# Expert rows added to their sum inside the loop: an MoE encoder layer with accumulating scatters in place of a gather at the end

## The chip, the cores and the metric

The kernel runs on one core of one Trainium2 chip. The metric is the device time of one execution in microseconds (us), the median of several runs. TensorE (PE) does the matrix products, VectorE (DVE) and ScalarE (ACT) the elementwise work and the copies out of PSUM (the accumulator memory, eight banks), GpSimd (POOL) elementwise work and the indirect DMAs, SyncE (SP) issues most of the other DMAs. SBUF is the on-chip memory of 128 partitions; "DRAM" below is the memory outside of it.

## The reference

One encoder layer on 1024 tokens of width 1024: a mixer (sliding-window attention beside gated linear attention), and then a mixture of experts in which each token goes to 4 of 32 experts. Each expert has three 1024 x 1024 matrices. The part that the change touches is the second half:

```python
h = rms_norm(x, norm2_g[l]) * (1.0 + sc2) + sh2
x = x + g2 * routed_experts(h, ...)

# routed_experts
logits = (xt @ w_router + b_router).astype(jnp.float32)
top_vals, top_idx = lax.top_k(logits, TOP_K)            # 4 of 32
top_w = jax.nn.softmax(top_vals, axis=-1)
...                                                     # tokens sorted by expert
def expert_block(args):
    tok, e = args
    xb = xt[tok]
    g = xb @ w_gate[e] + b_gate[e]
    u = xb @ w_up[e] + b_up[e]
    g = jnp.minimum(g, SWIGLU_LIMIT)
    u = jnp.clip(u, -SWIGLU_LIMIT, SWIGLU_LIMIT)
    act = g * jax.nn.sigmoid(SWIGLU_ALPHA * g) * (u + 1.0)
    return act @ w_down[e] + b_down[e]
...
y = jnp.zeros((T, D)).at[slot_tok].add(yb.reshape(P, D) * slot_w[:, None])
```

So each token's output is the sum of four expert rows, each times its softmax weight. All of it is float32.

## The kernel before, in words

The program is written out engine by engine: each engine has its own instruction list in the order of the code (`_(sp)`, `_(pool)`, `_(act)`, `_(dve)`, `_(pe)`), and semaphores join them (`wait_ge` before, `.then_inc` behind an instruction). There is no scheduler; the order of the code is the order of the work on each engine. Every DMA queue belongs to the engine that issues it. A DMA raises its semaphore by 16 when it has landed.

The work has three parts.

*Mixer and router.* The mixer works through 8 tiles of 128 tokens. The router stage follows, again by tiles: the output projection (`project_out`, L1889), the residual x1 (stored to `x1_dram`), the norm (GpSimd's `r2_pow`, L650 and L651, takes the power; VectorE's `norm_out` scales), the normed rows stored to `h2_dram` by SP (`store_c`, L525), the router's logits (TensorE's `router(t)` to bank gb), the choice of 4 experts (VectorE's `choose`), the rank of each token among those of its expert (TensorE's `rank(t)` to bank s_b, VectorE's `slots_of_tile`). From the rank comes a slot: expert e has CAP = 192 slots of its own, and rows past these go to up to MAXOV = 21 further blocks. GpSimd's `place(t)` scatters the token numbers into a table in DRAM, `slot_dram`, by four indirect DMAs a tile (L668). There is one tile of indices, `now_i`: VectorE waits at L1432 until the scatter of the tile before has landed. `now_token` holds the numbers that are scattered. SP's loads for tile t+2 (`load_c`, x_res at L493) are queued behind the stores of tile t.

The table is first cleared by GpSimd: `zero_i` is set (L655), stored in two DMAs (L658, L659), and their landing waited for. All this stands ahead of `r2_pow(0)` in GpSimd's list.

*The 32 expert blocks.* A block is one expert with at most 192 rows: 128 main rows, and 64 more, which are computed only if the expert has over 128 (a "heavy" block; others are "light"). The weights of an expert come in 12 chunks of 1 MB (`raw`), four each of gate, up and down. TensorE takes each product in three passes: ScalarE rounds a chunk to its high part (`high_part`, L940, `w_hi`), and VectorE or GpSimd subtracts to get the low part (`low_part`, `w_lo`; VectorE L1530, GpSimd L702 for four chunks a block, of which the last three are chunks 9, 10 and 11). Chunk 11 is the last of the down projection, so TensorE's last products of a block wait for GpSimd's last low part. GpSimd also reads the next block's list of tokens (`load_ids`, L686 and L687, to `slot_ids`) and gathers its rows of h (`gather`: L694 to `x_got`, 128 rows, L696 to `rest_io`, 64 rows).

The output rows of block b come out of PSUM early in block b+1. ScalarE copies the main rows to `y_out` (`take_y`, L997) and the lower half of the 64 further rows to `fold_down` (`copy_down`, L966); VectorE adds the upper half to it (`take_rest`, L1606, into `rest_io`). ScalarE's queue then stores them into `rows_dram` (`store_rows`, two plain DMAs, 512 and 256 KB).

*The last stage.* When all rows are stored, GpSimd gathers for every token its four rows (`fetch`, L736, 32 indirect DMAs of 128 rows, four `rows` buffers), VectorE multiplies each by its weight and adds up (`combine`, 32 instructions), multiplies by the gate g2 and adds the residual (L1682, 16 instructions). SP loads x1 and stores the result (`residuals`, L574), tile by tile.

## Time and profile before

| | |
|---|---|
| median of 3 runs | 2470.93 us (2467.8 to 2471.13) |
| the profiled execution's own time | 2471.23 us |
| span in the profile, first to last instruction | 2469.5 us |
| mean granted TensorE clock | 0.941 |
| DMA | 547.28 MB, mean 222 GB/s |
| stages | mixer and router to about 788 us, expert blocks to about 2379 us, last stage to 2469.5 us |

How to read the profile: the page gives for each engine its busy time, for groups of instructions the busy time, the mean of one and the idle time just before them with what ended it. In the rows below "L702" is a line of the kernel, "w_lo<-raw,w_hi" is out and in by the program's names (buffer numbers left out), "[4.41 <-ACT w_hi L940]" says that the engine had idled for 4.41 us and that ScalarE's instruction on w_hi of L940 ended it. Where a row says "x3", three like instructions stand in one. The view of windows gives, for a stretch of the span, what each engine did, in this order: length of the stretch, then busy us and count of PE, PE's weight loads, DVE, ACT and POOL, then the granted clock, the DMA share (1 is all 16 DMA engines busy) and GB/s. TensorE's clock is given as a share of the full 2.4 GHz, so that 0.5 is 1.2 GHz.

### The profile page before, as it was taken

The numbers are of one execution on the slowest core, as the hardware profiler recorded it, in microseconds if no ns is written. First come the engines' busy times: TensorE is split into PE (matmuls) and PEld (weight loads), VectorE is DVE, ScalarE is ACT, GpSimd is POOL, SyncE is SP. The second block draws the span as 40 slices with busy tenths as digits, with TensorE's granted clock in tenths as the row PEclk, the third lists the DMA queues.
The fourth block names the chain that finished last, engine by engine and source line by source line (L and its number), as shares of the span: only waits on it lengthen the run. The fifth ranks groups of instructions, "written<-read, shape, count | busy, mean of one in ns | idle before, by whom it ended". The sixth has DMA issues, their size and how long they took to land.

```text
span 2469.5 us, 31476 instructions
## 1 busy us (share of the span) xinstructions
PE 2191.2 (89%) x9872; PEld 1639.3 (66%) x9873; DVE 1578.3 (64%) x1876; ACT 1203.9 (49%) x1490; POOL 965.7 (39%) x419
## 2 busy tenths in 40 slices
PE   6599999997984999999999999999999999999950
PEld 2356666664543787788788877887778787877840
DVE  1056666655446565687688766875657685756866
ACT  0022222222012564587588745874557575755830
POOL 0311111100124443375376633662335463533754
PEclk9799999997995999999999999999999999999985
DMA  9201111113364586699799966996669796967948
GB/s 349 72 9 52 51 51 51 42 43 139 129 200 151 198 296 213 231 368 334 254 371 374 359 212 219 369 350 210 214 211 319 257 360 216 320 205 245 370 150 300
DMA packets 254056, 547.28 MB, mean 222 GB/s; under 512 B 17100, under 2 KB 17532, under 8 KB 252872
## 3 DMA queue, kind: packets, MB, share of 16 engines
q1 hardware_dynamic: 231656, 478.89, 55.7%
q0 software_dynamic: 15200, 42.83, 5.5%
q10 hardware_dynamic: 7168, 25.17, 2.6%
q8 instruction: 15, 0.25, 0.0%
q14 instruction: 17, 0.14, 0.0%
HBM read 504.84 MB, written 42.00 MB: 221 GB/s over the span
## 4 chain that ended last, share of the span: by engine, by line
PE 72%; DVE 14%; DMA 5%; issue 4%; POOL 2%; ACT 2%; SPq 0%; DVEq 0%; POOLq 0%; ACTq 0%
PE pj L2090 14%; PE pj L2092 13%; PE pj L2091 13%; PE pj L1727 6%; DVE w_lo L1530 5%; PE pj L2083 2%; DMA rows<-rows_dram,slot_main 2%; PE gb L2095 2%; PE gb L2096 2%; PE sa L2096 2%; PE sa L2095 2%; PE pj L1889 2%; DMA slot_dram<-now_token,now_i 1%; PE pj L1707 1%; PE pj L1734 1%
## 5 line engine op out<-in xcount | busy, mean ns | idle before, releaser
L702 POOL TENSOR_TENSOR w_lo<-raw,w_hi 128x2048 fp32r<-128x2048 f32 x128 | 643.7, 5040 | 593.3 <-ACT w_hi L940 593.3
L940 ACT CAST w_hi<-raw 128x2048 fp32r<-128x2048 f32 x384 | 720.6, 1911 | 1.5
L1530 DVE TENSOR_TENSOR w_lo<-raw,w_hi 128x2048 fp32r<-128x2048 f32 x256 | 632.8, 2522 | 3.6 <-ACT w_hi L940 1.8
L2090 PE MATMUL pj<-w_hi,xT 128*128 128x512 f32 x1024 | 406.2, 397 | 0.0
L2092 PE MATMUL pj<-w_lo,xT 128*128 128x512 f32 x1024 | 403.0, 394 | 0.0
L2091 PE MATMUL pj<-w_hi,xT 128*128 128x512 f32 x1024 | 402.5, 393 | 0.0
L2090 PEld LDWEIGHTS pj<-w_hi,xT 128*128 128x128 f32 x1024 | 194.8, 190 | 47.2 <-issue 6.2
L2092 PEld LDWEIGHTS pj<-w_lo,xT 128*128 128x128 f32 x1024 | 194.1, 190 | 41.2
L2091 PEld LDWEIGHTS pj<-w_hi,xT 128*128 128x128 f32 x1024 | 194.2, 190 | 39.9
L2090 PE MATMUL pj<-w_hi,actT 128*128 128x512 f32 x512 | 203.3, 397 | 14.4 <-DVE actT L1599 10.1
L1727 PE MATMUL pj<-w_in_sb,hT 128*128 128x512 f32 (+1 forms) x512 | 210.3, 563 | 0.9 <-DVE hT L1143 0.9
L2091 PE MATMUL pj<-w_hi,actT 128*128 128x512 f32 x512 | 199.7, 390 | 0.0
L2092 PE MATMUL pj<-w_lo,actT 128*128 128x512 f32 x512 | 199.6, 390 | 0.0
L1727 PEld LDWEIGHTS pj<-w_in_sb,hT 128*128 128x128 f32 x512 | 98.8, 198 | 94.0 <-issue 87.1
L990 ACT CAST actT<-tr 128x512 fp32r<-128x512 f32 x64 | 37.6, 587 | 205.9 <-PE tr L2030 204.8
L694 POOL DMA_INDIRECT x_got<-h_dram,slot_ids x33 | 50.4, 1527 | 210.5 <-PE gb L2021 133.7
L2090 PEld LDWEIGHTS pj<-w_hi,actT 128*128 128x128 f32 x512 | 96.1, 188 | 40.6 <-DVE actT L1599 14.6
L960 ACT CAST fold<-gb 64x512 fp32r<-64x512 f32 x64 | 37.3, 583 | 166.4 <-PE gb L2096 113.6
L2083 PE MATMUL pj<-bias_hl,sel 128*128 128x512 f32 x192 | 82.3, 428 | 38.3 <-DVE sg_sb L1575 34.0
L1553 DVE TENSOR_TENSOR sg_sb<-pj,sg_sb 128x512 f32<-128x512 f32 x64 | 44.3, 692 | 110.1 <-ACT sg_sb L972 109.7
L2092 PEld LDWEIGHTS pj<-w_lo,actT 128*128 128x128 f32 x512 | 96.1, 188 | 20.7
L2091 PEld LDWEIGHTS pj<-w_hi,actT 128*128 128x128 f32 x512 | 96.2, 188 | 19.2
(332 smaller groups left out, 3554.4 us busy)
## 6 DMA issues: line engine op xcount, KB each, us to landing
raw<-in_w_gate SPq DMA_DIRECT2D x128, 1024.0 KB, 7.2
raw<-in_w_up SPq DMA_DIRECT2D x128, 1024.0 KB, 7.3
raw<-in_w_down SPq DMA_DIRECT2D x128, 1024.0 KB, 5.2
rows_dram<-y_out ACTq DMA_DIRECT2D x32, 512.0 KB, 6.9
ada_late<-in_w_ada SPq DMA_DIRECT2D x7, 2048.0 KB
ada<-in_w_ada SPq DMA_DIRECT2D x5, 2048.0 KB
w_in_sb<-in_w_in SPq DMA_DIRECT2D x1, 9280.0 KB, 29.0
rows_dram<-rest_io ACTq DMA_DIRECT2D x32, 256.0 KB, 7.2
```

What stands on the lines that cost most here:

```text
L694: nc.gpsimd.indirect_dma_start(x_got[:], None, h2_dram, bass.IndirectOffsetOnAxis(slot_ids[:, 0:1], 0)).then_inc(x_gathered, 16)
L702: nc.gpsimd.tensor_tensor(w_lo[ci][:], raw[ci][:], w_hi[ci % NHI][:].bitcast(F32), ALU.subtract).then_inc(lo_pool, 1)
L940: nc.scalar.copy(w_hi[ci % NHI][:], raw[ci][:]).then_inc(hi_ready, 1)
L1530: nc.vector.tensor_tensor(w_lo[ci][:], raw[ci][:], w_hi[ci % NHI][:].bitcast(F32), ALU.subtract).then_inc(lo_dve, 1)
L1727: ins = nc.tensor.matmul(bank, hT[:, k, :], w_in[:, k, col:col + width], start=(k == 0), stop=(k == KT - 1))
L1889: ins = nc.tensor.matmul(bank[:], y_in[s][:, k, :], w_o[:, k, half * 512:(half + 1) * 512], start=(k == 0), stop=(k == KT - 1))
L2083: nc.tensor.matmul(main[:], sel[:, blk, 0:P], bias_hl[:, which, :], start=True, stop=False)
L2090: nc.tensor.matmul(main[:], moved[:, k, 0, :], hi, start=False, stop=False)
L2091: nc.tensor.matmul(main[:], moved[:, k, 1, :], hi, start=False, stop=False)
L2092: ins = nc.tensor.matmul(main[:], moved[:, k, 0, :], lo, start=False, stop=end)
L2095: nc.tensor.matmul(rest[:], both, hi, start=False, stop=False)
L2096: ins = nc.tensor.matmul(rest[:], both, lo, start=False, stop=end)
```

## The change

The sum over the four experts of a token is no longer made at the end from gathered rows. Each block's rows are multiplied by their weights as they are copied out of PSUM, and two indirect DMAs that add to their target scatter them onto `sum_dram`, one row of 4 KB per token. What it does, part by part:

- `slot_dram` has two words an entry, token and weight (`entry`, filled by `choose`). Slots that no token takes point to rows 1024 to 1215 of `sum_dram` and `h2_dram` (so-called pad rows), with weight 0. The table is longer (14464 entries and not 10880), since rows past an expert's 192 now have a dump entry each.
- `now_i` and `entry` have room for each tile: VectorE's wait for the scatter of the tile before is gone. GpSimd's `place(t-2)` stands where `place(t-3)` stood. The loops of VectorE and ScalarE over the tiles are written out for the last two tiles, and the last tile's `router` and `rank` use banks of their own (sa and pj2), so that `router(7)` goes ahead of `rank(6)`.
- GpSimd sets `zero_i` and `blank` (64 partitions x 1024 zeros), copies the pad numbers into `zero_i`, stores the table, fills `sum_dram` (1216 rows) and the 192 pad rows of `h2_dram` with zeros, and waits for all three before `r2_pow(0)`.
- In the loop the list is read by three DMAs into `ids_next`, copied to `ids_now` and a block later to `ids_out` (the 64 further entries are held twice, in partitions 0 to 63 and 64 to 127). ScalarE's `take_y` and `copy_down` and VectorE's `take_rest` multiply by the weight in `ids_out`; `take_rest` now writes to `fold_down`. `take_y` and `copy_down` wait for `rows_added`, the landing of the adds of the block before, and so does the copy to `ids_out`.
- GpSimd's `add_rows(b - 1)`, the two adding scatters, stands between its second and its third low part of block b. `store_rows` is gone from ScalarE.
- At the end SP loads x1 in four DMAs of 1 MB while the last block runs, waits for the last adds, and loads the sums in four DMAs of 1 MB; VectorE does 16 instructions (times g2, plus x1), and SP stores eight tiles.

```diff
@@ constants and tiles
-TABLE = LOOKED_UP + P * TOPK
+TABLE = LOOKED_UP + T * TOPK
-        slot_dram = nc.dram_tensor("slot_dram", [TABLE, 1], I32, kind="Internal").ap()
-        rows_dram = nc.dram_tensor("rows_dram", [SLOTS, D], F32, kind="Internal").ap()
+        slot_dram = nc.dram_tensor("slot_dram", [TABLE, 2], I32, kind="Internal").ap()
+        sum_dram = nc.dram_tensor("sum_dram", [T + CAP, D], F32, kind="Internal").ap()
+        blank = sb(start_d, "blank", [CH, D])
...
@@ _(sp), the end
+            sp.wait_ge(chunk_done, last * NCH + NHI)
+            for i in range(NT // 2):
+                sp.dma_start(res[i][:], pair(x1_dram, i)).then_inc(res_loaded, 16)
+            sp.wait_ge(rows_added, n_blocks * 32)
+            for i in range(NT // 2):
+                sp.dma_start(sums[i][:], pair(sum_dram, i)).then_inc(sums_loaded[i], 16)
+            for t in range(NT):
+                sp.wait_ge(added, 2 * t + 2)
+                sp.dma_start(out[0][t * P:(t + 1) * P, :], res[t // 2][:, t % 2, :]).then_inc(out_stored, 16)
...
@@ _(pool)
-            pool.dma_start(table[0:CH, :], zero_i[0:CH, :]).then_inc(table_cleared, 16)
-            pool.dma_start(table[CH:, :], zero_i[CH:, :]).then_inc(table_written, 16)
+            pool.dma_start(slot_dram.rearrange("(p n) a -> p (n a)", p=P),
+                           zero_i[:].rearrange("p n a -> p (n a)")).then_inc(table_cleared, 16)
+            pool.dma_start(sum_dram.rearrange("(p n) d -> p n d", p=CH),
+                           blank[:].unsqueeze(1).broadcast_to([CH, (T + CAP) // CH, D])).then_inc(table_cleared, 16)
+            pool.dma_start(h2_dram[T:, :].rearrange("(p n) d -> p n d", p=CH),
+                           blank[:].unsqueeze(1).broadcast_to([CH, CAP // CH, D])).then_inc(table_cleared, 16)
+            pool.wait_ge(table_cleared, 16 * 3)
...
+            def ids_to_out(b):
+                pool.wait_ge(ids_moved, b * 2 + 1)
+                if not (isinstance(b, int) and b == 0):
+                    pool.wait_ge(rows_added, b * 32)
+                nc.gpsimd.tensor_copy(ids_out[:], ids_now[:]).then_inc(ids_moved, 1)
+            def add_rows(b):
+                pool.wait_ge(ids_moved, b * 2 + 2)
+                pool.wait_ge(y_main, b * 2 + 2)
+                pool.wait_ge(y_rest, b * 2 + 2)
+                nc.gpsimd.indirect_dma_start(sum_dram, bass.IndirectOffsetOnAxis(ids_out[:, 0, 0:1], 0), y_out[:], None,
+                                             compute_op=ALU.add).then_inc(rows_added, 16)
+                nc.gpsimd.indirect_dma_start(sum_dram, bass.IndirectOffsetOnAxis(ids_out[0:CAP2, 1, 0:1], 0),
+                                             fold_down[0:CAP2].rearrange("p a n -> p (a n)"), None,
+                                             compute_op=ALU.add).then_inc(rows_added, 16)
+            def block_of(b):
+                ids_to_out(b - 1)
+                ids_to_now(b)
+                next_rows(b)
+                low_part(b, POOL_CHUNKS[0])
+                low_part(b, POOL_CHUNKS[1])
+                add_rows(b - 1)
+                low_part(b, POOL_CHUNKS[2])
+                low_part(b, POOL_CHUNKS[3])
...
@@ _(act)
-                wait(act, rows_stored, b * 32)
-                nc.scalar.copy(y_out[:, blk * WCOLS:(blk + 1) * WCOLS], (pj1, pj2)[blk][:]).then_inc(y_main, 1)
+                wait(act, rows_added, b * 32)
+                act.wait_ge(ids_moved, b * 2 + 2)
+                nc.scalar.activation(y_out[:, blk * WCOLS:(blk + 1) * WCOLS], (pj1, pj2)[blk][:], ACT.Copy,
+                                     scale=ids_out[:, 0, 1:2].bitcast(F32)).then_inc(y_main, 1)
-                if before is not None:
-                    store_rows(before)
...
@@ _(dve)
-                dve.wait_ge(table_written, t * 16 * TOPK + 16)
-                nc.vector.tensor_copy(now_i[:], now_slot[:]).then_inc(slots_now, 1)
+                nc.vector.tensor_copy(now_i[:, bass.ds(t, 1), :].rearrange("p a k -> p (a k)"),
+                                      now_slot[:]).then_inc(slots_now, 1)
+            for t in range(NT):
+                if t % 2 == 0:
+                    dve.wait_ge(sums_loaded[t // 2], 16)
+                part, kept = sums[t // 2][:, t % 2, :], res[t // 2][:, t % 2, :]
+                nc.vector.tensor_tensor(part, part, g2, ALU.mult).then_inc(added, 1)
+                dve.wait_ge(added, 2 * t + 1)
+                nc.vector.tensor_tensor(kept, kept, part, ALU.add).then_inc(added, 1)
...
@@ _(pe), the last tiles
             router(NT - 2)
             transpose_h2(NT - 1, 1)
+            router(NT - 1)
             rank(NT - 2)
-            router(NT - 1)
             rank(NT - 1)
```

How the instructions stand on GpSimd shows the two places at which the change adds to its list. First the router stage, where the table is cleared (zero_i is the cleared table's source, ss the norm's sum of squares, ro the mixer's output norm). Before:

```order
L631 TENSOR_TENSOR ro<-ro,const 128x4
L655 MEMSET zero_i 128x85
L658 DMA slot_dram<-zero_i 64x85
L659 DMA slot_dram<-zero_i 64x85
L650 TENSOR_SCALAR ss<-ss 128x1
L651 TENSOR_TENSOR ss<-ss,const 128x1
```

After the change (blank is the tile of zeros; h_dram is the name under which h2_dram is recorded):

```order
L616 TENSOR_TENSOR ro<-ro,const 128x4
L640 MEMSET zero_i 128x226
L641 MEMSET blank 64x1024
L643 CAST zero_i<-const 128x113
L645 DMA slot_dram<-zero_i 128x226
L647 DMA sum_dram<-blank 1216x1x1024
L649 DMA h_dram<-blank 192x1x1024
L635 TENSOR_SCALAR ss<-ss 128x1
L636 TENSOR_TENSOR ss<-ss,const 128x1
```

A second memset, a cast and two fills of 1216 and 192 rows stand between the mixer's last power and the first instruction on ss, which is `r2_pow(0)`; the two rows on slot_dram have become one.

Second, the body of the loop over the blocks on GpSimd (w_lo is a low part, x_got and rest_io are the gathered rows of the next block). Before:

```order
L694 DMA x_got<-h_dram,slot_ids 128x1024
L696 DMA rest_io<-h_dram,slot_ids 64x1024
L701 ISA
L702 TENSOR_TENSOR w_lo<-raw,w_hi 128x2048
L701 REGISTER_ALU
L702 TENSOR_TENSOR w_lo<-raw,w_hi 128x2048
L701 REGISTER_ALU
L702 TENSOR_TENSOR w_lo<-raw,w_hi 128x2048
L701 REGISTER_ALU
L702 TENSOR_TENSOR w_lo<-raw,w_hi 128x2048
```

After the change (ids_next, ids_now and ids_out are the list tiles, sum_dram is the target of the adding scatters; the entries ahead of these are the copies to ids_out and ids_now and the three list reads):

```order
L687 DMA rest_io<-h_dram,ids_next 64x1024
L692 ISA
L693 TENSOR_TENSOR w_lo<-raw,w_hi 128x2048
L692 REGISTER_ALU
L693 TENSOR_TENSOR w_lo<-raw,w_hi 128x2048
L726 REGISTER_ALU
L730 DMA sum_dram<-y_out,ids_out 1216x1024
L732 DMA sum_dram<-fold_down,ids_out 1216x1024
L692 REGISTER_ALU
L693 TENSOR_TENSOR w_lo<-raw,w_hi 128x2048
L692 REGISTER_ALU
L693 TENSOR_TENSOR w_lo<-raw,w_hi 128x2048
```

The four low parts stood with nothing but a register step between them; now the two scatters to sum_dram stand between the second and the third, and so ahead of the low parts of chunks 10 and 11. The scatters carry block b-1's rows.

## Rows read from the trace of the kernel before

**Rows 1.** The page: busy time and share of each engine.

```profile
PE 2191.2 (89%) x9872; PEld 1639.3 (66%) x9873; DVE 1578.3 (64%) x1876; ACT 1203.9 (49%) x1490; POOL 965.7 (39%) x419
```

**Rows 2.** Light and heavy block: us; busy by engine; clock, DMA share, GB/s.

```profile
1362.45:1399.98 37.53, 37.00 (x176) 30.33 (x175) 33.34 (x34) 32.34 (x33) 25.29 (x9) 1.00 1.05 377
1696.95:1762.69 65.74, 62.79 (x290) 50.27 (x289) 37.92 (x35) 32.61 (x33) 22.78 (x9) 1.00 0.65 215
```

**Rows 3.** PE on L2085, which counts the blocks with overflow rows.

```profile
L2085 PE MATMUL gb<-bias_hl,sel x26: 389/389/628, 793.2 to 2232.6; 128*128 128x512 f32 x26
```

**Rows 4.** GpSimd in a light block: start, us, instruction, idle before and releaser.

```profile
1331.08 1.63 POOL L694 DMA_INDIRECT x_got<-h_dram,slot_ids  x1 [4.96 <-DMA slot_ids<-slot_dram]
1333.02 1.81 POOL L696 DMA_INDIRECT rest_io<-h_dram,slot_ids  x1 [0.30 <-issue]
1337.70 4.64 POOL L702 TENSOR_TENSOR w_lo<-raw,w_hi 128x2048 fp32r<-128x2048 f32 x1 [2.87 <-ACT w_hi L940]
1346.76 15.75 POOL L702 TENSOR_TENSOR w_lo<-raw,w_hi 128x2048 fp32r<-128x2048 f32 x3 [4.41 <-ACT w_hi L940]
```

**Rows 5.** PE in that block: the first product of chunk 11.

```profile
1363.91 0.39 PE L2090 MATMUL pj<-w_hi,actT 128*128 128x512 f32 x1
```

**Rows 6.** ScalarE early in the next block.

```profile
1367.23 0.60 ACT L997 COPY y_out<-pj 128x512 f32<-128x512 f32 x1
...
1372.63 0.58 ACT L960 CAST fold<-gb 64x512 fp32r<-64x512 f32 x1 [1.27 <-PE pj L2092]
```

**Rows 7.** GpSimd by line: count, busy us, mean ns of one.

```profile
L694 POOL DMA_INDIRECT x_got<-h_dram,slot_ids x33 | 50.4, 1527 | 210.5 <-PE gb L2021 133.7 <-DMA slot_ids<-slot_dram 73.9 <-issue 2.9
```

**Rows 8.** DMA issue in that light block: size, median us to landing.

```profile
rest_io<-h_dram,slot_ids POOLq DMA_INDIRECT x1, 8.8
```

**Rows 9.** All engines at the first tiles of the router stage.

```profile
607.04 0.17 POOL L655 MEMSET zero_i<- 128x85 int32 x1
...
613.85 0.19 POOL L650 TENSOR_SCALAR ss<-ss 128x1 f32<-128x1 f32 x1 [4.93 <-ACT h L913]
...
617.30 0.34 SPq L525 DMA_DIRECT2D h_dram<-h  x1
...
620.68 0.35 SPq L493 DMA_DIRECT2D x_res<-in_x  x1
...
627.44 1.02 PE L1889 MATMUL pj<-w_o,y_in 128*128 128x512 f32 x2
```

**Rows 10.** DMA issues of that stretch: KB each, us to landing.

```profile
x_res<-in_x SPq DMA_DIRECT2D x2, 512.0 KB, 4.5
```

**Rows 11.** Last store pair: mostly 128 partitions first, then 64 alone.

```profile
2382.50:2383.00 0.50, 0.00 (x0) 0.00 (x0) 0.00 (x0) 0.00 (x0) 0.00 (x0) 1.00 1.03 385
2383.50:2384.00 0.50, 0.00 (x0) 0.00 (x0) 0.00 (x0) 0.00 (x0) 0.00 (x0) 0.51 0.84 188
```

**Rows 12.** Router stage: one early tile, then four late tiles together.

```profile
644.39:661.25 16.86, 16.86 (x62) 9.17 (x61) 9.62 (x27) 1.92 (x5) 0.73 (x2) 1.00 0.34 125
661.28:738.84 77.56, 69.69 (x238) 36.69 (x237) 35.70 (x100) 7.68 (x20) 22.49 (x24) 0.97 0.57 186
```

**Rows 13.** Waits in the router stage: total us, times, longest.

```profile
DVE now_token L1432 <- DMA slot_dram<-now_token,now_i: 35.1, 7, 8.3
```

**Rows 14.** GpSimd at the first list read.

```profile
771.27 0.60 POOL L686 DMA_DIRECT2D slot_ids<-slot_dram  x1 [1.45 <-DMA slot_dram<-now_token,now_i]
```

**Rows 15.** TensorE's restart at the first block.

```profile
792.61:797.61 5.00, 5.00 (x14) 3.98 (x15) 3.93 (x2) 2.83 (x2) 2.13 (x2) 0.63 0.25 73
```

**Rows 16.** All engines at the end: last row, first gather, last store.

```profile
2380.01 0.68 DVE L1606 TENSOR_TENSOR rest_io<-s_b,fold_down 64x512 f32<-64x512 f32 x1 [1.25 <-ACT fold_down L966]
...
2386.24 0.97 POOL L736 DMA_INDIRECT rows<-rows_dram,slot_main  x1 [11.11 <-issue]
...
2466.39 0.34 SPq L574 DMA_DIRECT2D out<-res  x1
```

**Rows 17.** VectorE by line in the last stage.

```profile
L1682 DVE TENSOR_TENSOR res<-res,acc 128x1024 f32<-128x1024 f32 x8 | 9.8, 1225 | 0.3
```

More of the change, by code:

```diff
@@ L590, in _ @@
-            with sp.Else():
-                residuals(out[0], 0)
-                for s in range(2):
-                    sp.wait_ge(c_stored[s], 16 * (NT + NT // 2))
+            n_blocks = sp.value_load(blocks[0:1, 0:1], min_val=NE, max_val=NE + MAXOV)
+            last = sp.value_load(blocks[0:1, 2:3], min_val=NE - 1, max_val=NE + MAXOV - 1)
+            pair = lambda d, i: d[2 * i * P:2 * (i + 1) * P, :].rearrange("(a p) d -> p a d", p=P)
+            sp.wait_ge(chunk_done, last * NCH + NHI)
@@ L719, in _, with next_rows @@
+            def next_rows(b):
+                pool.wait_ge(ids_moved, b * 2 + 1)
+                apart(pool)
                 load_ids(b + 1)
                 gather(b + 1)
[L721 to L729 removed]
```

277 lines of the change are left out of this document (109 added, 168 removed).

## The prediction, made before the changed kernel was run

> **What bounds the kernel now.** I read the page first. TensorE is busy for 2191.2 of 2469.5 us, 89% of the span [rows 1], so time can be won only where TensorE idles, and whatever makes it wait costs in full. Then I read windows. The span has three parts: mixer and router up to about 788 us, the 32 expert blocks up to 2379 us, and the last stage, 90 us in which TensorE does nothing. I looked next at two single blocks. A heavy block (with overflow rows) takes 65.74 us. A light one takes 37.53 us, with TensorE busy for 37.00 and a DMA share of 1.05: both are full at once, and ScalarE is busy for 32.34 us besides [rows 2]. The second group of products is issued twice to bank gb in every heavy block, and its first instruction appears 26 times: 13 heavy blocks, 19 light ones [rows 3]. The light ones decide what the loop costs, because in heavy ones every other engine has slack.
>
> **The loop, GpSimd.** The two plain stores leave ScalarE's queue and two adding scatters come into GpSimd's, between the second and the third of its four low parts. Queued behind them are the low parts of chunks 10 and 11, and TensorE waits for those. In a light block the last three low parts run back to back, from 1346.76 to 1362.51 [rows 4]; TensorE starts chunk 11 at 1363.91 [rows 5]. That leaves 1.40 us. What do two scatters take on GpSimd? The trace has no adding scatter. From below the nearest row is an undisturbed gather, 0.97 us [rows 16], with the gap of 0.30 behind each [rows 4]: 2.54 us for two. From above it is the mean of all gathers in the loop, 1.53 us [rows 7], which VectorE's work on the same memory has lengthened: 3.65 for two. At that place of the block VectorE works mostly on PSUM, so I take 2.9, nearer the lower end. GpSimd is then 2.9 − 1.40 = 1.5 us late for chunk 11 of every light block. This isn't recovered: the chain closes over TensorE. From its chunk 1 on ScalarE works through without idling until the high part of chunk 9, then come the GpSimd parts, then chunk 11 and the next block's chunks 0 and 1, which end the wait at 1372.63 [rows 6]. So 19 × 1.5 = **+28.5 us**, between 19 × 1.14 = 22 and 19 × 2.25 = 43. Something smaller than nothing has no place here, nothing leaves GpSimd; zero would need low parts that become quicker in their new place.
>
> **Things hidden in the loop.** Two copies of the index tile (GpSimd's smallest operation, 0.19 us [rows 9]) and a third list read (0.60 [rows 14]) fall where GpSimd idles for 2.87 and 4.41 us [rows 4]. If those 7.3 us were used up, they would cost 1.3 us per light block. The two stores taken from ScalarE were issued by its queue beside its running work: nothing. The scaling by the weight sits in copies that exist already: nothing. In a heavy block the low parts are far from due: nothing for the scatters either.
>
> **The router stage, cost.** GpSimd now fills sum_dram (1216 rows of 4 KB, 4.98 MB) and the pad rows of h2_dram (0.79 MB) from a tile of 64 partitions, and waits for their landing before its first r2_pow. Before, it cleared a small table from 607.04 on and did r2_pow(0) at 613.85 [rows 9]. Queued behind the wait: r2_pow(0), for it VectorE's norm_out(0), for that the store of h2, and behind that SP's loads for tile 2. The rate: while 128 partitions are stored, 385 GB/s at a share of 1.03; when only 64 are left, 188 at 0.84, so 224 at a full share [rows 11]. 5.77 MB at 224 are 25.7 us. With 4 us for two memsets, a cast and the issues, 2 us for two tile stores that run beside it, and 1 us for the landing, the wait ends at 639.7, and r2_pow(0) is 25.9 us late. From there to tile 2's data: h2 stored at 617.30, the load issued at 620.68, landed 4.5 us later [rows 9, 10], at 625.2; the projection of tile 2 began at 627.44, so 2.2 us of the delay are hidden: **+23.7 us**. TensorE comes back from idling at its lower clock; a restart shows 0.63 over 5 us [rows 15]: **+1.9 us**. At the rate of 128 partitions (374 at full share) the fill would take 15.4 us and the first term would be 13.4. At 188 it would be 29.
>
> The Trainium skill, "SBUF — State Buffer", section on Door 1, the DMA port swizzle, says that partitions 0 to 63 reach only 8 of 16 ports, with 196 GB/s measured at 1 MiB. By that figure the fill would take 29.4 us, 3.7 more than mine. The row agrees in kind: half the partitions, a little over half the rate.
>
> **The router stage, gain.** VectorE waited 35.1 us in 7 pieces for the scatter of the tile before, since there was one index buffer [rows 13]. With a buffer per tile this goes. What is late next is TensorE: an early tile that it fills takes 16.86 us, the four late ones 77.56 together, 19.39 each [rows 12]: 4 × 2.53 = **−10.1 us**. Behind the last tile, three more such waits stand in the chain to the first list read; the one shown is 1.45 [rows 14]: **−4.4 us** (bounds 0 and, by the mean wait, 15). The third list read: **+0.6**.
>
> **The last stage.** 32 gathers, 32 multiply-adds and 16 further steps become 4 loads of 1 MB of sums and 16 steps; x1 is loaded in the last block, which loads no weights. The last row is ready at 2380.7 [rows 16]. Two scatters issue until 2383.2 and land at about 2386.2, as late as the store pair did. The first sums land 5 us later (512 KB took 4.5 [rows 10]). Then 16 steps at 1.225 [rows 17] with a little between them, 20 us: 2411.3. The last store: 2469.5 − 2466.39 = 3.1 [rows 16], end at 2414.5. **−55 us** (−50 to −57). The later three loads come in well inside the 5 us that VectorE needs for a pair.
>
> **Sum.** 23.7 + 1.9 − 10.1 − 4.4 + 0.6 + 28.5 − 55 = −14.8. The profiled execution took 2471.23 us, 0.3 more than the median 2470.93, which is nothing at this accuracy. **Forecast: 2456 us.** One measurement can tell some 0.2% from no change, 5 us.
>
> **Rivals.**
> *The adds land late (slower).* ScalarE's take_y and copy_down reuse y_out and fold_down, and GpSimd's copy to ids_out its tile, only when the adds of the block before have landed. In a light block the first scatter issues at 1352.0; take_y of the next is due at 1367.23, plus the 1.5 of above, plus ScalarE's idle 1.27 [rows 6], less 0.2 for the copy. So the pair has 17.8 us from first issue to last landing; beyond that each us costs TensorE one in each light block. The gather pair takes 1.95 + 8.8 = 10.7 [rows 4, 8]. If reading what is added to doubles the time, it is 1.95 + 17.6 = 19.6: 1.8 over, 18 times, +32 us: 2488. For it: queues are full in light blocks (share 1.05). Against it: the adds write from SBUF, and that period is now 1.5 us longer. It decides from 17.8 us on. The same doubling lets the weights' loads fall behind only by about 1 us per block.
>
> The Trainium skill, "Collectives: The Full Stack", section on the bandwidth ceiling and the fold count, says that an adding transfer reads two sources for each write on the same ring and so halves the rate. That is the doubling; no row of this trace can show it.
>
> *The scatters cost GpSimd the upper end.* 3.65 for the pair and 0.3 for a low part that runs beside VectorE: 2.55 × 19 = 48, total +5: 2476.
> *The scatters cost the loop nothing,* because TensorE or ScalarE sets another order of waits than I read: 2428. Against it: there is no idle time between the three low parts.
> *The fill is as fast as 128 partitions.* 2446; it is inside the forecast's own range.
>
> **How the numbers follow.** Forecast as worked out, 0.50, with its own range 2440 to 2472; late adds 0.20; the dear scatters 0.12; the free loop 0.12; something else 0.06, more likely slow. The range runs from 2426 to 2500. Faster than 2466: 0.43 + 0.12 + 0.02 from the cases, and some of the dear ones: 0.58. Within 5 us: 0.12. Slower: 0.30.
>
> **What would show it.** In the new profile: GpSimd's wait for the fill up to about 640 and r2_pow(0) right behind it; TensorE idle from 627 to about 651; late tiles at 17 us; light blocks of 39.0 us in which TensorE waits for GpSimd's w_lo once, before chunk 11; heavy ones unchanged; from the last product to the end 35 us and not 90. Wrong would be: light blocks of 37.5 (the scatters are free), or over 40 with ScalarE waiting at take_y for the adding DMA (they land late), or a fill that ends by 629.

## The result, and the profile after

| | before | after |
|---|---|---|
| median | 2469.72 us (2467.8 to 2471.13, 4 runs) | 2505.89 us (2504.27 to 2509.47, 4 runs) |
| ratio | | 1.0148, 95% interval 1.0132 to 1.0164 |
| the profiled execution, its span | 2471.23, 2469.5 us | 2504.27, 2502.6 us |

The change makes the kernel 36 us slower; the forecast was 2456, with a range up to 2500. The page of the changed kernel, against [rows 1] and [rows 7] (the two scatters are the two rows on sum_dram):

```profile
span 2502.6 us, 31520 instructions
...
PE 2212.7 (88%) x9872; PEld 1648.0 (66%) x9873; DVE 1620.2 (65%) x1829; ACT 1221.0 (49%) x1490; POOL 1111.3 (44%) x551
...
L1540 DVE TENSOR_TENSOR w_lo<-raw,w_hi 128x2048 fp32r<-128x2048 f32 x256 | 716.3, 2848 | 6.3 <-ACT w_hi L968 6.3
```

From the same trace, GpSimd's new operations by line (busy us, mean ns of one, idle before):

```profile
L730 POOL DMA_INDIRECT sum_dram<-y_out,ids_out x32 | 85.3, 2665 | 10.5 <-DVE fold_down L1616 5.3 <-issue 5.2
L732 POOL DMA_INDIRECT sum_dram<-fold_down,ids_out x32 | 48.2, 1505 | 9.8 <-issue 9.8
L722 POOL COPY ids_out<-ids_now 128x4 int32<-128x4 int32 x32 | 40.4, 1263 | 0.0
L714 POOL COPY ids_now<-ids_next 128x4 int32<-128x4 int32 x32 | 28.7, 898 | 7.8 <-POOL ids_out L722 7.8
```

A row of the page hides where the time went; the stages show it. I take the first copy to y_out in each block as the block's mark. The first mark comes at 858.6 before and 871.3 after; from the first to the last mark the loop takes 1518.2 and 1591.1; from there to the end of the span it is 92.7 and 40.2. So: router stage +12.7 (forecast +11.7), last stage −52.5 (forecast −55), loop +72.9 (forecast +28.5). Those add up to the 33.1 between the spans. The loop is where the prediction went wrong, by 44 us.

Block by block the loop is uneven. Light blocks that took 37.5 us take 38.6 or 45, by turns. A heavy block of after and, a little later, two light neighbours by windows (columns as in [rows 2]):

```profile
1177.00:1242.60 65.60, 62.68 (x281) 49.92 (x280) 39.99 (x35) 32.98 (x33) 36.11 (x19) 0.97 0.72 223
1284.31:1329.70 45.39, 40.49 (x181) 32.44 (x180) 42.92 (x35) 32.77 (x33) 32.12 (x17) 0.96 0.97 310
1329.70:1368.30 38.60, 35.92 (x169) 29.15 (x169) 34.27 (x33) 32.89 (x33) 30.37 (x9) 1.00 1.05 361
```

VectorE is busy for 8.65 us more in the long one (42.92 against 34.27), for nearly the same instructions (x35, x33). Six blocks are of this kind; they are 6.8 to 8.2 us longer than before, 45.9 together. Eleven of the other light ones are 1.0 to 1.1 longer each, 11.9 together; the twelve heavy blocks between the marks are 11.6 longer in all, and the first and the last block 3.5. Here is GpSimd in the long block (start, us, instruction, idle before it and what ended it):

```profile
1281.52 2.75 POOL L722 COPY ids_out<-ids_now 128x4 int32<-128x4 int32 x1
1284.53 1.97 POOL L714 COPY ids_now<-ids_next 128x4 int32<-128x4 int32 x1 [0.25 <-POOL ids_out L722]
1287.34 0.63 POOL L675 DMA_DIRECT2D ids_next<-slot_dram  x1 [0.85 <-POOL ids_now L714]
1287.97 1.11 POOL L677 DMA_DIRECT2D ids_next<-slot_dram  x2
1294.55 1.02 POOL L685 DMA_INDIRECT x_got<-h_dram,ids_next  x1 [5.47 <-DMA ids_next<-slot_dram]
1295.88 0.93 POOL L687 DMA_INDIRECT rest_io<-h_dram,ids_next  x1 [0.30 <-issue]
1296.83 4.59 POOL L693 TENSOR_TENSOR w_lo<-raw,w_hi 128x2048 fp32r<-128x2048 f32 x1
...
1302.63 5.42 POOL L693 TENSOR_TENSOR w_lo<-raw,w_hi 128x2048 fp32r<-128x2048 f32 x1 [1.21 <-ACT w_hi L968]
```

and VectorE and TensorE meanwhile:

```profile
1297.91 14.49 DVE L1540 TENSOR_TENSOR w_lo<-raw,w_hi 128x2048 fp32r<-128x2048 f32 x3
...
1301.47 0.50 PE L2078 MATMUL pj<-w_hi,xT 128*128 128x512 f32 x1 [2.04 <-POOL w_lo L693]
1310.26 0.50 PE L2078 MATMUL pj<-w_hi,xT 128*128 128x512 f32 x1 [2.33 <-DVE w_lo L1540]
```

The reader is to see three things. The copies, 0.19 us where nothing disturbs them, take 2.75 and 1.97. Behind them comes the list read, 5.47 us of waiting for it, then the gather, and only then low part 5, with no idle time left (in [rows 4] there were 2.87). And this low part, starting at 1296.83, now lies beside VectorE's low parts 6, 7 and 8, and so does low part 9 from 1302.63 on; the three take 14.49 us. They take 6.9 in light blocks in which low part 5 is nearly over when they begin. TensorE waits twice, and behind the second wait its granted clock is 0.57 over the 4 us from 1311 on, most of it at the lower level of 1.2 GHz.

The short block behind it shows what the scatters do (GpSimd; then TensorE's first product of chunk 11 and ScalarE's next mark):

```profile
1353.53 1.64 POOL L730 DMA_INDIRECT sum_dram<-y_out,ids_out  x1 [0.17 <-issue]
1355.47 1.46 POOL L732 DMA_INDIRECT sum_dram<-fold_down,ids_out  x1 [0.30 <-issue]
1356.43 9.65 POOL L693 TENSOR_TENSOR w_lo<-raw,w_hi 128x2048 fp32r<-128x2048 f32 x2
1365.52 2.75 POOL L722 COPY ids_out<-ids_now 128x4 int32<-128x4 int32 x1
...
1366.13 0.50 PE L2078 MATMUL pj<-w_hi,actT 128*128 128x512 f32 x1 [1.47 <-POOL w_lo L693]
...
1368.30 0.69 ACT L1028 ACTIVATE y_out<-pj,ids_out 128x512 f32<-128x512 f32 x1 [0.99 <-POOL ids_out L722]
```

Its mark is at 1329.70, and that of the light block of [rows 4] at 1329.71, so the times can be held side by side. The last low part ends at 1366.08 and not at 1362.51, 3.6 us late; TensorE starts chunk 11 at 1366.13 and not at 1363.91 [rows 5], 2.2 late. The next mark is only 1.07 late, and another wait makes it so: `take_y` needs the copy to `ids_out`, which is queued behind that low part. ScalarE waits for this copy in 13 blocks, 15.7 us in all. The rest of TensorE's lateness shows behind the mark, where ScalarE's next `fold` of gb comes at 1375.00 and not at 1372.63 [rows 6], 2.4 late. So by these marks a part of what the scatters cost is counted in the block behind.

How long a low part takes alone and how long beside the other engine's, the distribution in the kernel before tells (minimum, median, maximum in ns):

```profile
L1530 DVE TENSOR_TENSOR w_lo<-raw,w_hi x256: 2276/2284/6703, 782.2 to 2359.2; 128x2048 fp32r<-128x2048 f32 x128
L702 POOL TENSOR_TENSOR w_lo<-raw,w_hi x128: 4562/4620/6653, 806.8 to 2370.5; 128x2048 fp32r<-128x2048 f32 x128
```

The longest of VectorE is 6703 − 2284 = 4419 above its median, nearly one whole instruction of GpSimd. GpSimd's longest is 2033 above, nearly one of VectorE. The two don't share; one stands still until the other is done. The Trainium skill, "SBUF — State Buffer", section "Who interferes with whom", has it so: a VectorE instruction with two inputs in SBUF and a GpSimd instruction that reads SBUF use one port pair, and the later one blocks for the whole of the other. The rows agree. For the sum this means that a low part of GpSimd that comes 1 us late doesn't cost 1 us; it can cost VectorE, and then TensorE, 4.4.

### The profile page after: what moved, and what is told of

Same layout as the page of the kernel before. It is cut to its first block, busy times and chain, and to the rows that moved or that the text cites. A ratio compares the mean times of both kernels' runs of the same rounds, so it can differ in the third digit from the quotient of the medians.

```text
span 2502.6 us, 31520 instructions
## 1 busy us (share of the span) xinstructions
PE 2212.7 (88%) x9872; PEld 1648.0 (66%) x9873; DVE 1620.2 (65%) x1829; ACT 1221.0 (49%) x1490; POOL 1111.3 (44%) x551
## 4 chain that ended last, share of the span: by engine, by line
PE 45%; issue 18%; POOL 15%; DVE 13%; DMA 5%; ACT 2%; SPq 0%; POOLq 0%; PEld 0%; DVEq 0%; PEldq 0%; ACTq 0%
POOL w_lo L693 9%; PE pj L1713 6%; DVE w_lo L1540 6%; PE pj L2078 5%; PE pj L2079 5%; PE pj L2080 5%; PE pj L1875 3%; PE gb L2083 2%; PE gb L2084 2%; DMA ids_next<-slot_dram 2%; PE sa L2084 2%; PE sa L2083 2%; DMA h_dram<-blank 1%; PE pj L1693 1%; POOL sum_dram L730 1%
## 5 line engine op out<-in xcount | busy, mean ns | idle before, releaser
L693 POOL TENSOR_TENSOR w_lo<-raw,w_hi 128x2048 fp32r<-128x2048 f32 x128 | 651.8, 5176 | 450.5 <-ACT w_hi L968 450.4
L1540 DVE TENSOR_TENSOR w_lo<-raw,w_hi 128x2048 fp32r<-128x2048 f32 x256 | 716.3, 2848 | 6.3 <-ACT w_hi L968 6.3
L2078 PE MATMUL pj<-w_hi,xT 128*128 128x512 f32 x1024 | 413.1, 403 | 23.9 <-DVE w_lo L1540 12.3
L2079 PE MATMUL pj<-w_hi,xT 128*128 128x512 f32 x1024 | 408.2, 399 | 0.0
L2078 PEld LDWEIGHTS pj<-w_hi,xT 128*128 128x128 f32 x1024 | 197.8, 193 | 77.0 <-DVE w_lo L1540 14.8
L2079 PEld LDWEIGHTS pj<-w_hi,xT 128*128 128x128 f32 x1024 | 197.5, 193 | 40.8
L1020 ACT CAST actT<-tr 128x512 fp32r<-128x512 f32 x64 | 37.5, 586 | 221.6 <-PE tr L2018 220.8
L2078 PEld LDWEIGHTS pj<-w_hi,actT 128*128 128x128 f32 x512 | 96.1, 188 | 73.0 <-DVE arT L1606 25.6
L685 POOL DMA_INDIRECT x_got<-h_dram,ids_next x33 | 48.2, 1461 | 190.7 <-PE gb L2009 108.4
```

Source lines behind the costliest of these rows:

```text
L685: nc.gpsimd.indirect_dma_start(x_got[:], None, h2_dram, bass.IndirectOffsetOnAxis(ids_next[:, 0, 0:1], 0)).then_inc(x_gathered, 16)
L693: nc.gpsimd.tensor_tensor(w_lo[ci][:], raw[ci][:], w_hi[ci % NHI][:].bitcast(F32), ALU.subtract).then_inc(lo_pool, 1)
L1540: nc.vector.tensor_tensor(w_lo[ci][:], raw[ci][:], w_hi[ci % NHI][:].bitcast(F32), ALU.subtract).then_inc(lo_dve, 1)
L2078: nc.tensor.matmul(main[:], moved[:, k, 0, :], hi, start=False, stop=False)
L2079: nc.tensor.matmul(main[:], moved[:, k, 1, :], hi, start=False, stop=False)
```

## The experiments

Each kernel ran beside the kernel before, on one chip; ratios are to that. "Loop" is the time from first to last mark, 1518.2 before and 1591.1 after.

### The fill

**e_late_wait**

```diff
-            pool.wait_ge(table_cleared, 16 * 3)
...
                 r2_pow(t)
+                if t == 2:
+                    pool.wait_ge(table_cleared, 16 * 3)
                 place(t - 2)
```

> After the change, with one edit: GpSimd waits for the landing of the three fills not before its first r2_pow but before its first place, two tiles later. Theory that the wait for the fill alone delayed the router stage (31.0 us of idling before r2_pow(0)): r2_pow(0) goes back to about 614, tile 2 no longer waits, the first block starts some 24 us earlier, and the time falls from 2506 to about 2482. Rival, that the fill's traffic itself holds the stage's loads up: r2_pow(0) early, but tiles 1 and 2 wait for x_res instead, and the gain is under 10 us: 2497 or more.

2497.69 us, ratio 1.0104 (1.0087 to 1.0120): 8 us less than after, so the rival. r2_pow(0) is at 615.7, but the stage still stalls. SP's queue and TensorE:

```profile
619.20 0.87 SPq L524 DMA_DIRECT2D h_dram<-h  x1
635.47 0.36 SPq L490 DMA_DIRECT2D y_in<-y_dram  x1
...
650.53 5.17 PE L1876 MATMUL pj<-w_o,y_in 128*128 128x512 f32 x6 [20.64 <-DMA x_res<-in_x]
```

SP waits from 619 to 635 for the stores of tile 0 to land, because the fill occupies the DMA engines (share 1.00 at 203 GB/s from 618 to 624). Taking the wait away moved it to another queue.

**e_fill128** stores the same bytes from 128 partitions.

```diff
-        blank = sb(start_d, "blank", [CH, D])
+        blank = sb(start_d, "blank", [P, D])
...
-                           blank[:].unsqueeze(1).broadcast_to([CH, (T + CAP) // CH, D])
+                           blank[:, 0:512].unsqueeze(1).broadcast_to([P, 19, 512])
```

> After the change, but the zeros are stored from 128 partitions at the old place, the same 5.77 MB. If the number of partitions sets the rate, as the last store pair of the kernel before suggests (385 and 188 GB/s), the fill lands after 15 to 17 us and not 31, and the time falls by 14 to 15 us to 2491. If the writing to DRAM sets it, the fill takes 31 us as before and the time stays at 2506 within 3.

2492.38 us, ratio 1.0089 (1.0072 to 1.0106), 13.5 less than after. The wait of r2_pow(0), of after and then of this run (us, times, longest):

```profile
POOL ss L635 <- DMA h_dram<-blank: 31.0, 1, 31.0
```

```profile
POOL ss L635 <- DMA h_dram<-blank: 17.5, 1, 17.5
```

The partitions set the rate: 5.77 MB in 31.0 us are 186 GB/s, in 17.5 they are 330. Those 31.0 stand against my 25.7 plus 1 for the landing. The 29.4 worked out in the prediction from the Trainium skill ("SBUF — State Buffer", Door 1) come nearer, and so would 30.7 us, 5.77 MB at the 188 GB/s of [rows 11].

**e_fill_early** fills in the mixer, from the tile `onehot`, which nothing uses until the router.

```diff
             norm_in(1)
+            blank = onehot[:, 0:4].rearrange("p t k e -> p (t k e)")
+            nc.gpsimd.memset(blank, 0.0).then_inc(table_zero, 1)
+            pool.wait_ge(table_zero, 1)
+            pool.dma_start(sum_dram..., blank.unsqueeze(1).broadcast_to([P, 19, 512])).then_inc(table_cleared, 16)
```

> After the change, with the zeros for sum_dram and the pad rows of h2_dram stored from 128 partitions during the first mixer tiles (the tile is that of onehot, which nothing uses until the router), and only the slot table cleared at the old place. Both theories of the fill (its wait, or its traffic beside the tile stores and loads) say that its cost goes wholly: r2_pow(0) at about 614, tile 2 at 627, first block 24 us earlier than after: 2506 - 24 = 2482. If the fill disturbs the first mixer tiles instead, those get longer by up to its 15 us.

2474.85 us, ratio 1.0016 (1.0006 to 1.0026), 31 less than after. The first mark is at 841.9: 29.4 earlier than after, and 16.6 earlier than before. So the fill cost 29.4 (forecast 23.7 + 1.9), and the rest of the router change gained 16.6 (forecast 10.1 + 4.4 − 0.6 = 13.9). The mixer isn't disturbed by over some 1 us: GpSimd sets zero_i, behind the mixer, at 607.6, against 606.5 in after and 607.0 before.

### The loop: which addition, and by what mechanism

**e_no_copies**

```diff
                 ids_to_out(b - 1)
...
-                ids_to_now(b)
                 next_rows(b)
```

> After the change, but the two copies of the list at the head of each block (ids_out, ids_now) are left out; ids_out is filled once, from the list of block 0, so every block's rows are weighted and added with block 0's list (the output is another; the work besides is the same). Theory A, the head of the block: the copies take 0.7 to 2.8 us each on GpSimd beside VectorE and stand ahead of the list read, the gather and the low part of chunk 5, so in every other light block TensorE waits for chunk 5 and its clock falls afterwards. Then the blocks of 44 to 46 us go and all light ones take 38.6: six times 6.6 less, 39 us, 2467. Theory B, the adding scatters ahead of chunks 10 and 11 do it all: within 5 us of 2506.

2487.04 us, ratio 1.0052 (1.0036 to 1.0069); loop 1571.8. Neither theory: 19 us less than after. Of the ten light blocks that took 37.5 before, six now take 39.7 to 40.0 and four 43.3 to 45.9. GpSimd's list reads, which took the place of the copies beside VectorE's work, went from 0.63 and 0.57 us each to 0.91 and 0.85.

**e_stores**

```diff
-                add_rows(b - 1)
...
+                if before is not None:
+                    store_rows(before)
                 act_high(b, 0, False)
```

> After the change, but the rows of a block go by two plain DMAs from ScalarE's queue to a buffer in DRAM, where they went before, and GpSimd issues no scatters in the loop; the copies of the list stay, and the sums read at the end are zeros. Theory A (the copies at the head alone): the 44 to 46 us blocks stay, only the 1.1 us of every light block go: about 2506 - 19 = 2487. Theory B (the scatters alone): light blocks of 37.5 again, 73 us less: 2433. If the two only decide together, because GpSimd's work of a light block no longer fits into it, the result is that of B although the copies stay.

2464.05 us, ratio 0.9967 (0.9950 to 0.9984); loop 1555.7. Again between the two. Without scatters the six blocks still take 43 us, and all the other light ones take what they took in the kernel before. So the 1.1 us by which eleven marks come late need the scatters, and the head of the block alone suffices for the long ones. Two neighbouring blocks of this run differ in little else than when low part 5 starts. First the long one (42.98 us): GpSimd's low parts 5 and 9, VectorE's low parts 6 to 8, TensorE; then the next one (37.53 us), GpSimd's low part 5 and VectorE's three:

```profile
1098.98 4.64 POOL L694 TENSOR_TENSOR w_lo<-raw,w_hi 128x2048 fp32r<-128x2048 f32 x1
...
1106.67 5.81 POOL L694 TENSOR_TENSOR w_lo<-raw,w_hi 128x2048 fp32r<-128x2048 f32 x1 [3.05 <-ACT w_hi L967]
...
1101.95 12.68 DVE L1549 TENSOR_TENSOR w_lo<-raw,w_hi 128x2048 fp32r<-128x2048 f32 x3
...
1115.95 0.49 PE L2080 MATMUL pj<-bias_hl,sel 128*128 128x512 f32 x1 [3.08 <-DVE actT L1618]
...
1140.62 4.63 POOL L694 TENSOR_TENSOR w_lo<-raw,w_hi 128x2048 fp32r<-128x2048 f32 x1 [5.05 <-ACT w_hi L967]
...
1144.94 6.86 DVE L1549 TENSOR_TENSOR w_lo<-raw,w_hi 128x2048 fp32r<-128x2048 f32 x3
```

In the first, low part 5 starts 9.3 us behind the block's mark at 1089.67 and ends 1.7 us into VectorE's three; in the second, 8.0 behind 1132.65 and ends 0.3 into them. VectorE's first then stands still for 1.4 us more, which brings its third behind the start of low part 9 at 1106.67, and there it stands still for 4.4: together the 5.8 by which 12.68 is above 6.86. So 1.3 us of lateness cost the block 5.5.

**e_copies_on_before** is the converse: the kernel before with the copies alone.

```diff
             with pool.Fori(0, n_blocks) as b:
+                nc.gpsimd.tensor_copy(ids_out[:], ids_now[:]).then_inc(ids_moved, 1)
+                pool.wait_ge(ids_moved, b * 2 + 3)
+                nc.gpsimd.tensor_copy(ids_now[:, 0:1], slot_ids[:, 0:1]).then_inc(ids_moved, 1)
+                pool.wait_ge(ids_moved, b * 2 + 4)
                 load_ids(b + 1)
```

> The kernel before with two small GpSimd copies at the head of each block, each waited for, ahead of the list read; nothing else. Theory C: the list read starts 1 to 4 us later, so does low part 5 in some light blocks, and those become 43 us as in the run without scatters, where six blocks were 5.5 us longer: up to +33 us, 2504, if the copies alone suffice. If the third list read of the change is needed too, the low part stays within its 2.9 us of slack and the time is that of before within 5 us.

2490.91 us, ratio 1.0077 (1.0060 to 1.0094); loop +19.7. The same six blocks become longer, by 2.8 to 4.3 us. Operations that I had priced at nothing cost 20 us by themselves.

**e_low5_first**

```diff
-                gather(b + 1)          # was part of next_rows(b)
...
                 low_part(b, POOL_CHUNKS[0])
+                gather(b + 1)
                 low_part(b, POOL_CHUNKS[1])
```

> After the change, with GpSimd's gather of the next block's rows moved behind the low part of chunk 5 (copies and list read stay ahead of it, the adding scatters stay between chunks 9 and 10). Theory C, the collision: nothing is wrong with the head itself, but the gather waits for the list, low part 5 is queued behind the gather, starts 1 to 2 us late and then runs beside VectorE's low parts 6, 7 and 8, which take 4.2 us each instead of 2.3; this gives the blocks of 44 to 46 us. Then low part 5 starts 8.0 us into each light block, no light block is over 39, and the time is 2506 - 39 = 2467 or a little less. Theory B', that GpSimd simply has more work than a light block holds: the same work in another order gives the same time within 8 us.

2482.58 us, ratio 1.0041 (1.0029 to 1.0052), 23 less than after and 16 more than expected. The alternation is gone, as theory C says: the ten light blocks of this kind all take 39.9, and VectorE's low parts 6 to 8 are undisturbed (6.88 us in the block at 1319.86), though low part 5 starts 9.3 us behind the mark and not 8.0. But 39.9 is 2.4 more than before, where the expectation kept the 38.6 of the short blocks of after. That is as much as showed behind the mark above, and six blocks of e_no_copies have nearly the same length. It fits a cost of the scatters of some 2.4 us for an ordinary light block, and not 1.1; no run takes the scatters alone out of e_low5_first to show it.

**e_low5_adds** puts the scatters, then the gather, behind low part 5.

```diff
                 low_part(b, POOL_CHUNKS[0])
-                low_part(b, POOL_CHUNKS[1])
                 add_rows(b - 1)
+                gather(b + 1)
+                low_part(b, POOL_CHUNKS[1])
```

> As the run with low part 5 ahead of the gather, but the order is low part 5, adding scatters, gather, low part 9, 10, 11. Theory C: the blocks of 44 to 46 us are gone as there, and the scatters are no longer ahead of chunks 10 and 11; low part 9 starts some 1.6 us late (3.6 for the scatters and 2.4 for the gather in a gap of 4.4), which costs 0 to 1 us in each light block: 2440 to 2455. If the gather now lands too late for the transposes of the next block, light blocks grow by over 2 us: above 2470.

2505.90 us, ratio 1.0133 (1.0116 to 1.0150). Light blocks take 44; the last branch of the expectation holds, TensorE waits for the gathered rows at the next transposes:

```profile
1123.79 1.09 PE L2004 MATMUL tr<-ident_sb,rest_io 64*128 64x64 f32 x8 [3.58 <-DMA rest_io<-h_dram,ids_next]
```

Heavy blocks, on the other hand, take 59.8 and 63.0 us and not 62.7 to 67.4: quicker than in the kernel before. Low part 9 started later there, in the last 1.4 us of VectorE's three: they took 6.68, and GpSimd did the waiting (5.87 for 4.62). This pointed to the same collision in the kernel before, where I had called heavy blocks slack.

**e_adds_early**

```diff
                 low_part(b, POOL_CHUNKS[0])
-                low_part(b, POOL_CHUNKS[1])
                 add_rows(b - 1)
+                low_part(b, POOL_CHUNKS[1])
```

> After the change, with the two adding scatters one place earlier, between the low parts of chunks 5 and 9, where GpSimd idled 4.41 us in light blocks of the kernel before. Theory A+B as above (the scatters delay chunk 11, which costs 1.1 us in each light block, and the copies at the head the rest): the 1.1 us go, and GpSimd ends each block 3 us earlier, so the head is in time: light blocks 37.5 to 38, about 2440. If the head alone decides, whenever the block before ended: 2506 - 20 = 2486. If VectorE's rows (take_rest) come too late for that place: no gain.

2452.42 us, ratio 0.9918 (0.9901 to 0.9935), 53 less than after. That is 12 more than the 2440 expected: five of the ten light blocks take 38.0, four some 39.4 and one 42.1, where 37.5 to 38 were expected; what holds up the longer ones wasn't followed. ScalarE's wait for `ids_out` is gone. One swapped line turns the change from a loss into a gain.

**e_plain** asks what the adding itself costs.

```diff
-                nc.gpsimd.indirect_dma_start(sum_dram, ..., y_out[:], None, compute_op=ALU.add)
+                nc.gpsimd.indirect_dma_start(sum_dram, ..., y_out[:], None)
```

> After the change, but the two scatters of each block overwrite their target and do not add (so the sums are those of the last expert of each token alone). If adding costs something of its own (two reads for each write, a slower landing), the scatters land clearly sooner than the 8.0 and 5.8 us of after, or take less than 2.7 and 1.5 us on GpSimd, and the time falls below 2495. If what counts is only that GpSimd issues indirect DMAs at that place beside VectorE: the same issue times within 0.2 us and the time within 5 us of 2506.

2480.12 us, ratio 1.0037 (1.0023 to 1.0051), 26 less than after; loop 1567.4. On GpSimd:

```profile
L730 POOL DMA_INDIRECT sum_dram<-y_out,ids_out x32 | 65.3, 2039 | 10.5 <-DVE fold_down L1614 5.3 <-issue 5.2
L731 POOL DMA_INDIRECT sum_dram<-fold_down,ids_out x32 | 33.4, 1044 | 9.8 <-issue 9.8
```

A pair takes 3.08 us and not 4.17, and lands after 6.3 and 4.6 us and not 8.0 and 5.8. With the cheaper pair the marks of the short light blocks are back at 37.5, since the copy to `ids_out` is in time for `take_y`. The scatters aren't free even so: in the short block at 1322.37 TensorE starts chunk 11 1.1 us late by the mark, against 2.2 in after, and the next `fold` of gb comes 1.2 late, against 2.4.

### The collision by itself, and a better kernel

**e_apart9_before** adds one wait to the kernel before.

```diff
                 pool.wait_ge(hi_ready, b * NCH + ci + 1)
+                if ci == 9:
+                    pool.wait_ge(lo_dve, b * 8 + 8)
                 nc.gpsimd.tensor_tensor(w_lo[ci][:], ...)
```

> The kernel before, with one wait more: GpSimd's low part of chunk 9 waits until VectorE has finished its low part of chunk 8, so the two never run side by side there. Theory C, the collision: in heavy blocks VectorE's low parts 6 to 8 now take 11.1 us because low part 9 of GpSimd starts in the middle; apart they take 6.7, TensorE no longer waits 2.6 us at the bias of the second group and its clock doesn't fall. 13 heavy blocks become 2.8 to 4.4 us shorter, light ones stay (low part 9 starts 2.2 us later, 1 us before it is due at the end): 36 to 57 us less, 2414 to 2435. Rival: TensorE waits there for the sigmoid and the products on VectorE, not for the low parts; then nothing is won and the later low part costs up to 1 us a block: 2471 to 2490.

2422.87 us, ratio 0.9805 (0.9789 to 0.9821): 48 us won by making GpSimd wait. A heavy block of the kernel before, GpSimd's low part 9, VectorE's three, and TensorE:

```profile
995.18 5.89 POOL L702 TENSOR_TENSOR w_lo<-raw,w_hi 128x2048 fp32r<-128x2048 f32 x1 [7.24 <-ACT w_hi L940]
...
992.11 11.10 DVE L1530 TENSOR_TENSOR w_lo<-raw,w_hi 128x2048 fp32r<-128x2048 f32 x3
...
1003.96 0.47 PE L2083 MATMUL pj<-bias_hl,sel 128*128 128x512 f32 x1 [2.61 <-DVE sg_sb L1575]
```

and the same block with the wait:

```profile
991.89 4.61 POOL L704 TENSOR_TENSOR w_lo<-raw,w_hi 128x2048 fp32r<-128x2048 f32 x1 [10.94 <-DVE w_lo L1532]
...
985.12 6.69 DVE L1532 TENSOR_TENSOR w_lo<-raw,w_hi 128x2048 fp32r<-128x2048 f32 x3
```

VectorE needs 4.4 us less, TensorE's wait is gone and with it the clock's fall (0.57 from 1004 to 1008, against 1.00 from 991 to 1001), and the block takes 62.9 us where it took 67.4. Light blocks stay at 37.5. VectorE's longest low part in the whole run is now 2477 ns.

**e_apart9_after** is the same edit on after.

> After the change, with the same wait (low part 9 of GpSimd behind low part 8 of VectorE). Theory C: heavy blocks 2.8 to 4.4 us shorter as above (36 to 57 less), but in light blocks low part 9, the scatters (4.2), 10 and 11 follow from 19.2 us on and end some 3 us late: light blocks of 40 to 41 and not 38.6, with the late head the 45 us ones stay: 19 times 1.5 to 2.5 more. Together 2480 to 2500. Rival as above: over 2506.

2468.16 us, ratio 0.9988 (0.9979 to 0.9998). Heavy blocks are shorter (61.2 and 63.0), light ones at 41.9 to 43.6 (expected 40 to 41, and 45); the sum came out lower than the 2480 at which the expectation began.

**e_best1** combines e_adds_early, e_fill_early and this wait.

> After the change with three edits together: the adding scatters between low parts 5 and 9, low part 9 behind VectorE's low part 8, and the fill in the mixer from 128 partitions. If they add up: 2452 (scatters early), minus 31 (fill), minus 36 to 57 (heavy blocks); light blocks as in the run with the scatters early, 38 to 39.4: 2364 to 2385. If the light blocks now end late because low part 9 starts later: up to 2 us in 19 blocks more, 2420.

2373.30 us, ratio 0.9609 (0.9593 to 0.9625), 97 us quicker than before and within the 2364 to 2385 expected. Heavy blocks 59.8 and 63.0, light ones 37.5 to 41.2. GpSimd's low parts now all take 4.61:

```profile
L696 POOL TENSOR_TENSOR w_lo<-raw,w_hi 128x2048 fp32r<-128x2048 f32 x128 | 588.8, 4611 | 360.4 <-ACT w_hi L971 234.0
```

**e_best2** moves the two copies to VectorE as well.

```diff
                 act_low(b, 1, True)
+                ids_to_out(b)
+                if more:
+                    ids_to_now(after)
                 x_low(after, 1)
```

> As the run before, and the two copies of the list go to VectorE, behind its low part of the activations at the end of a block, so GpSimd's head has the list read and the gather only. Theory C: low part 5 is never late, all light blocks take 37.5 to 38, 5 to 20 us less than the run before. Rival, that the copies wait on VectorE for the landing of the adds: light blocks over 39.

2372.21 us, ratio 0.9601 (0.9585 to 0.9617): no difference from the run before, where 5 to 20 us less were expected. Its light blocks take 38.3 and 39.2, so the rival's sign is there, but not its reason: VectorE's copy to `ids_out` doesn't wait for the adds. It takes 2.4 us itself and stands ahead of VectorE's first low part, for which TensorE then waits 0.7 us (block at 1264.49). Low part 5 is still late, 10.5 us behind the mark, straight behind the gather. So the copies now stand in VectorE's way; how much of the 1.7 above 37.5 is theirs wasn't measured.

## Why the prediction was wrong, point by point

- **The failed step: "Things hidden in the loop".** I priced two copies at 0.19 us [rows 9] and set them and the third list read against 7.3 us of idle time [rows 4], with 1.3 us per light block if that were used up. Four errors are in this. The 0.19 is from a stretch in which VectorE was not at work; beside it the copies took up to 2.78 us, with 1.1 more between them and the read. The 4.41 of the idle time lies behind low part 5, so only the 2.87 ahead of it was cover. And the price for going over was taken as one us for each us late, when it is the 4.4 of a collision and then TensorE's clock. And the copy to ids_out isn't hidden at all where it is late: `take_y` waits for it. The copies on the kernel before cost 20 us, the changed head without scatters 37.5 in the loop, where the prediction has nothing.
- **"In a heavy block the low parts are far from due"**: the heavy blocks of after are 11.6 us longer in all, not unchanged. More than that, low part 9 of the kernel before was not late but too early, and cost 2.8 to 4.5 us in every heavy block. Missing this hid a gain of 48 us that was open without the change.
- **The two scatters on GpSimd**: path right, size off. The forecast has 2.9 us for the pair with its gaps. In the short block above it takes 3.6, close to my upper end of 3.65, and less the slack of 1.40 that makes 2.2, which is what TensorE was late. Where VectorE's low parts run beside it, it takes more (3.47 and 1.73 in the long block; means 2.67 and 1.51). So an ordinary light block loses 2.2 to 2.4 us and not 1.5. Leaving the scatters out takes 35.4 off the loop of after; I had 28.5, and 43 as the upper bound. TensorE waits twice, at chunk 10 and at chunk 11, and not once.
- **The rival "the adds land late"** is out: over all 32 blocks the copy to ids_out never waited for them (idle before it 0.0); 8.0 us after the issue they are down. ScalarE did wait at `take_y`, the sign that I gave for this rival, but for GpSimd's copy and not for the DMA. The window of 17.8 us was also read too wide: I took the first scatter to issue at 1352.0, with the three low parts of [rows 4] equally long; in after it issues 1.5 us later, as low part 9 alone takes 6.6. The rule behind it, two reads for a write (the Trainium skill, "Collectives: The Full Stack", "The bandwidth ceiling: the fold count and why AG ≠ RS ≠ AR"), shows in the landing as 8.0 against 6.3 us, a factor of 1.3 and not 2.
- **The fill**: mechanism right, size off. 29.4 us measured from the run that moves it, 25.6 forecast; the rate was 186 GB/s and not 224, and tile 2's projection began at 655.1 and not at the 651 forecast.
- **The gain of the slot buffers**: 16.6 against 13.9. Late tiles took 16.9 us, as forecast from [rows 12].
- **The last stage**: −52.5 against −55. From the end of the second scatter (2471.0) to VectorE's first step (2480.2) it took 9.2 us; I had 8.0.
- **What stays open**: how the loss of 72.9 us in the loop divides between head and scatters. The head without scatters makes 37.5, the scatters without copies 53.6, both 72.9. They don't add. The third list read is in both runs, and no run prices it alone; that a late end of one block is a late head of the next would do the same, and isn't shown apart. A share for each would be arbitrary.

## What to carry to other kernels

Where VectorE and GpSimd both run operations with two SBUF inputs, look at the minimum, median and maximum of each group in the trace before: a maximum that is the median plus the other engine's instruction is a collision, and an engine that starts earlier may then cost more than one that waits. Price a small operation on GpSimd by the stretch that it is going to, and find what is queued behind it and what that would run beside, not how long the engine idles over a whole block. A mark in a block shows only what is late ahead of it: before a cost is read off block lengths, look at where each engine stands behind the mark. When an added DMA fill delays a stage, move the traffic and not only the wait.

## What the runs showed of the hardware that was not expected

- A low part of VectorE (2.28 us) that meets one of GpSimd (4.62) takes up to 6.70: it stands still for the other's whole instruction. A 128x4 copy on GpSimd takes 0.19 us, and up to 2.78 beside VectorE.
- An adding scatter of 128 rows of 4 KB takes GpSimd 2.67 us on average in this loop (1.59 to 3.49), a plain one at the same place 2.04; for 64 rows 1.51 and 1.04.
- A store from 64 partitions ran at 186 GB/s, the same bytes from 128 at 330.
